# Key-key products over all four array quarters, scalar rows laid out by chunk and pair, and own inputs loaded in parts

## What was changed

The first stage's products of a tile become one call of 32 matmuls, which goes over the four pairs of row half and column half of the array; the PSUM tile `psK` has two banks, the second shared with the gates' product, and ScalarE copies both halves at one position. The calls stand at positions 3 and 4 of the next block (5 and 6 of the last), and most steps of the solve come three positions later. In the second stage the scalar rows are laid out with a partition for each chunk and pair of heads, so that three kinds times two halves are turned in six transposes of 128 columns instead of 24 of 24 rows. The loads of x go from the SP queue to ScalarE's queue. The own inputs are loaded in three steps (mask and `egq`, then `DT`, then `qk_T`), and the mask, the subtraction and the exponential go by tile over four steps.

```diff
-    POS, SCAN_LAST, KK_LAST = 8, 5, 4
+    POS, SCAN_LAST, KK, KK_LAST = 8, 5, (3, 4), (5, 6)
...
-        psAB = ph.ps("a_psAB", [P, 512])
-        psK = ph.ps("a_psK", [P, 512])
+        psK = ph.ps("a_psK", [P, 2, 512])
+        psAB = psK[:, 1]
...
+        for t in range(2 * BLOCKS):
+            b, x = (t // 2 + 1, KK[t % 2]) if t // 2 < BLOCKS - 1 else (t // 2, KK_LAST[t % 2])
+            kk_at[b, x] = t
...
-            plan = [("load_near", 4), ("load_decays", 2), ("load_betas", 6), ("kvar", 7), ("lnk", 7), ("args", 8), ("diff", 9),
+            plan = [("load_near", 6), ("load_decays", 2), ("load_betas", 6), ("kvar", 10), ("lnk", 10), ("args", 11), ("diff", 12),
...
+                if kk_before[b]:
+                    pe.wait_ge(kk_ok, kk_before[b])
...
-            def keys_keys(t, half):
+            def keys_keys(t, b):
+                a, x = t % 2, act[t // 2 % 2]
+                pe.wait_ge(silu, AT[t // 2, 2 * PAIRS - 1] + 1)
+                pe.wait_ge(ab_s, S_AB * b + 2)
+                if t:
+                    pe.wait_ge(kk_ok, t)
                 for p in range(PAIRS):
-                    for c2 in range(2):
-                        last = nc.tensor.matmul(psK[c2 * C:(c2 + 1) * C, p * C:(p + 1) * C], x[rows_e, 1, 2 * a + c2, p, :],
+                    for e, c2 in ((0, 0), (1, 1), (0, 1), (1, 0)):
+                        rows_e, at = slice(e * C, (e + 1) * C), slice(a * P + c2 * C, a * P + (c2 + 1) * C)
+                        last = nc.tensor.matmul(psK[c2 * C:(c2 + 1) * C, e, p * C:(p + 1) * C], x[rows_e, 1, 2 * a + c2, p, :],
                                                 x[rows_e, 1, 2 * a + c2, p, :], start=True, stop=True)
...
-        (rows,) = ph.overlaid(("d_rows", [SCALARS * H, s.SEQ], F32))
+        (rows,) = ph.overlaid(("d_rows", [LATE // 2 * PAIRS, 2, SCALARS, P], F32))
...
-                    eng.dma_start(there[at:at + H].rearrange("q (t n) -> q t n", n=P),
-                                  d.scalars[x, chunks].rearrange("(t c) (y b) i -> (c y) t (b i)", c=2, b=2)).then_inc(ok, 16)
+                    eng.dma_start(there[:, :, (KETR, GJ).index(x), :],
+                                  d.scalars[x, chunks].rearrange("(z c) (y b) i -> (c y) z (b i)", z=n, b=2)).then_inc(ok, 16)
...
+            def load_x(n):
+                if n >= XBUFS:
+                    e.wait_ge(prod, ends[n - XBUFS] + 1)
...
+                    e.dma_start(x[n % XBUFS][:, :, 0:m].bitcast(F32), d.xT[visits[n][0], i, :, :, 0:m]).then_inc(x_in[n % XBUFS], 16)
...
+    QUERIES, MASKED = OWN_LOAD - 2, OWN_LOAD + 3
...
+                if n == QUERIES:
+                    load_query_decays()
                 if n == OWN_LOAD:
-                    load_own()
+                    load_own_decays()
+                if n == OWN_LOAD + 2:
+                    load_own_channels()
...
-            def own_mask():
-                g.wait_ge(own_in, OWN_IN)
-                g.tensor_tensor(DT[:, :, :, :].rearrange("p n y i -> p (n y) i"), DT[:, :, :, :].rearrange("p n y i -> p (n y) i"),
-                                mask[:, :].unsqueeze(1).to_broadcast([P, OWN * H, C]), ALU.add).then_inc(g_dd, 1)
+            def own_mask(q):
+                x = DT[:, 2 * q:2 * q + 2].rearrange("p n y i -> p (n y) i")
+                g.wait_ge(egq_in, 16 * 4)
+                g.wait_ge(dt_in, 16 * 2)
+                g.tensor_tensor(x, x, mask[:, :].unsqueeze(1).to_broadcast([P, H, C]), ALU.add).then_inc(g_dd, 1)
...
-                if n == OWN_LOAD + 1:
-                    own_mask()
+                if 0 <= n - MASKED < OWN:
+                    own_mask(n - MASKED)
```

More of the change, by code:

```diff
@@ L262, in project_a @@
         kk_at = {}
[L263 to L266, removed]
+        for t in range(2 * BLOCKS):
+            b, x = (t // 2 + 1, KK[t % 2]) if t // 2 < BLOCKS - 1 else (t // 2, KK_LAST[t % 2])
+            kk_at[b, x] = t
+        kk_before = [sum(c < b for c, x in kk_at) for b in range(BLOCKS)]
         x_steps = {(b, x): [] for b in range(LAST) for x in range(POS)}
@@ L297, in project_a @@
         for n in range(SOLVED):
-            plan = [("load_near", 4), ("load_decays", 2), ("load_betas", 6), ("kvar", 7), ("lnk", 7), ("args", 8), ("diff", 9),
-                    ("scalars", 9), ("decay", 10), ("near", 11), ("start", 11)]
-            plan += [("rec", j, 12 + (j + 1) * REC_SLOTS // B) for j in range(1, B - 1)]
-            plan += [("solved", 12 + REC_SLOTS), ("store", 14 + REC_SLOTS)]
+            plan = [("load_near", 6), ("load_decays", 2), ("load_betas", 6), ("kvar", 10), ("lnk", 10), ("args", 11), ("diff", 12),
+                    ("scalars", 12), ("decay", 13), ("near", 14), ("start", 14)]
+            plan += [("rec", j, 15 + (j + 1) * REC_SLOTS // B) for j in range(1, B - 1)]
+            plan += [("solved", 15 + REC_SLOTS), ("store", 17 + REC_SLOTS)]
             for *step, at in plan:
@@ L474, in step @@
                             spill(t)
[L475 to L479, removed]
+                    if (b, x - 1) in kk_at:
+                        store_kk(kk_at[b, x - 1])
                     if x == POS - 1 and b < BLOCKS:
@@ L631, in conv_silu, with take_kk @@
                 e.activation(two, two, ACT.Silu).then_inc(silu, 2)
-            def take_kk(t, half):
-                e.wait_ge(kk_ps, 2 * t + half + 1)
+            def take_kk(t):
+                e.wait_ge(kk_ps, t + 1)
                 if t >= 2:
                     e.wait_ge(kk_out[t % 2], KK_OUT * (t // 2))
-                e.activation(kk[t % 2][:, :, :].rearrange("p (a e b) i -> p e a b i", a=2, e=2)[:, half],
-                             psK[:, 0:PAIRS * C].rearrange("p (a b i) -> p a b i", a=2, b=2), ACT.Copy).then_inc(kk_ok, 1)
+                for half in range(2):
+                    op = e.activation(kk[t % 2][:, :, :].rearrange("p (a e b) i -> p e a b i", a=2, e=2)[:, half],
+                                      psK[:, half, 0:PAIRS * C].rearrange("p (a b i) -> p a b i", a=2, b=2), ACT.Copy)
+                op.then_inc(kk_ok, 1)
             def gates(kind, q):
@@ L1076, in project_b_delta @@
     OWN_AT = 2 * T0 - OWN
+    QUERIES, MASKED = OWN_LOAD - 2, OWN_LOAD + 3
+    assert QUERIES > LATE_LOAD[1] and MASKED + 2 + OWN <= 2 * T0
     assert finished(len(units) - 1) <= OWN_AT and OWN_LOAD > LATE_LOAD[1]
@@ L1155, in project_b_delta @@
             "t_ks", "v_r", "t_vn", "s_vn", "t_ds", "v_state", "g_sgt"))
[L1156 to L1157 removed]
+        (dt_in, egq_in, qk_in, v_dd, g_dd, s_dt, s_eg, g_qd, t_own, v_nq, s_qsq, v_qss, v_floor) = (ph.sem(f"d_{k}") for k in (
+            "dt_in", "egq_in", "qk_in", "v_dd", "g_dd", "s_dt", "s_eg", "g_qd", "t_own", "v_nq", "s_qsq", "v_qss", "v_floor"))
         (t_qs, t_o, s_o, v_o, s_osq, v_oss, g_var, g_orn, g_zg, g_o1, g_out) = (ph.sem(f"d_{k}") for k in (
@@ L1228, in load_scalars @@
         def load_scalars(eng, there, chunks, ok, kinds):
+            n = there.shape[1]
             for x in kinds:
                 if x == MID:
-                    for c in range(2):
+                    for z in range(n):
                         for a in range(2):
-                            at = 2 * H + c * PAIRS
-                            eng.dma_start(there[at:at + PAIRS].rearrange("q (t a i) -> q a t i", a=2, i=C)[:, a],
-                                          d.scalars[x, chunks].rearrange("(t c) (a y) i -> c a y t i", c=2, a=2)[c, a]).then_inc(ok, 16)
-                else:
-                    at = H * (KETR, GJ).index(x)
-                    eng.dma_start(there[at:at + H].rearrange("q (t n) -> q t n", n=P),
-                                  d.scalars[x, chunks].rearrange("(t c) (y b) i -> (c y) t (b i)", c=2, b=2)).then_inc(ok, 16)
+                            each = slice(chunks.start + (chunks.stop - chunks.start) // n * z, chunks.start + (chunks.stop - chunks.start) // n * (z + 1))
+                            eng.dma_start(there[:, z, 2, a * C:(a + 1) * C], d.scalars[x, each].rearrange("c (a y) i -> a c y i", a=2)[a]).then_inc(ok, 16)
+                else:
+                    eng.dma_start(there[:, :, (KETR, GJ).index(x), :],
+                                  d.scalars[x, chunks].rearrange("(z c) (y b) i -> (c y) z (b i)", z=n, b=2)).then_inc(ok, 16)
         block = stack.enter_context(nc.Block())
@@ L1267, in load @@
                     load_UT(sp, x)
[L1269 to L1274, removed]
             def store_b(u):
@@ L1313, in load_late, with load_query_decays @@
                     sp.wait_ge(t_p, LATE_TURN[i - 1] // 2 + 2)
-                load_scalars(sp, rows_late[:, :], group_of(i), late_in, (KETR, GJ, MID))
+                load_scalars(sp, rows_late, group_of(i), late_in, (KETR, GJ, MID))
                 sp.dma_start(gt_all[:, group_of(i), :], d.gt[group_of(i)].partition_broadcast(P)).then_inc(late_in, 16)
-            def load_own():
+            def load_query_decays():
+                sp.wait_ge(l_solve_out, 32 * SOLVES)
```

(63 more changed lines are left out.)

51 lines of the change are left out of this document (21 added, 30 removed).

## The program it belongs to

```python
xn = rms_norm(h, ln_g); proj = xn @ w_in                      # q, k, v, a, b, z_a, q_b, k_b, v_b, z_b
conv = silu(causal depthwise conv of width 4 (qkv_a))
beta = sigmoid(b); g = -exp(a_log) * softplus(a + dt_bias)    # per frame and head
gc = cumsum(g) within a chunk of 64; decay = exp(gc_i - gc_j) for j <= i
kk = einsum('bhnid,bhnjd->bhnij', k, k)                       # 64 chunks, 8 heads, 64 x 64
lower = strict(beta * kk * decay) + I                         # solved per chunk
qk = einsum('bhnid,bhnjd->bhnij', q, k) * decay
step: v_new = u - w s;  o = (q e^gc) s + qk v_new;  s = s * e^gc_end + k_tail^T v_new
```

## Baseline

| what | value |
|---|---|
| time, median of 2 runs | 1463.61 us (1461.49 to 1465.72) |
| the profiled execution | 1457.64 us, span of its slowest core (core 2) 1455.9 us |
| spans of the eight cores | 1434.2 to 1455.9 us |
| busy, of core 2's span | TensorE 84%, VectorE 55%, ScalarE 43%, GpSimd 23% |
| TensorE between 608 and 640 us | 2.52 us busy of 32, DMA engines 0.66 busy |
| scalar rows of the second stage | issued at 622.88 us, last one there at 638.30 us |
| waits of the group B products (L1762) for x | 21.9 us in three waits after 690 us, the longest 17.2 us |
| between 1040 and 1066 us | TensorE 4.34 us busy of 26, DMA engines 0.95 busy |
| granted clock, 64 to 608 us | 0.90 on core 2, 0.98 on core 0 |

### One profiled run, no edit

The page is one execution under the profiler, slowest core; times in us unless marked ns, Lnnn a source line. Parts: engine busy times, 40 slices in busy tenths (PEclk is TensorE's granted clock), DMA queues, the critical chain, the costliest instruction groups (busy, mean ns, idle before and its releaser), DMA issues. The chain is left out here.

```text
span 1455.9 us, 31936 instructions; the slowest of 8 cores (1434.2 to 1455.9 us)
## 1 busy us (share of the span) xinstructions
PE 1224.9 (84%) x13017; PEld 1025.2 (70%) x13017; DVE 793.6 (55%) x1633; ACT 621.7 (43%) x1084; POOL 333.4 (23%) x430
## 2 busy tenths in 40 slices
PE   4899999899999999734998879995668756969997
PEld 3899999899898999622566556763446634657886
DVE  4544798898979794313576325741124334755322
ACT  5756767667676753403322214231122223644111
POOL 4412122213131210020544332221023631000000
PEclk9788899999999888755999779997886566989999
DMA  7323273627385837198365978988775463335210
GB/s 192 88 71 86 70 108 107 109 76 124 86 123 145 156 101 105 53 172 209 87 181 156 134 168 220 238 217 138 191 188 107 109 204 92 110 102 191 63 32 17
DMA packets 280342, 186.67 MB, mean 128 GB/s; under 512 B 195026, under 2 KB 242770, under 8 KB 275972
## 3 DMA queue, kind: packets, MB, share of 16 engines
q1 hardware_dynamic: 266500, 159.01, 47.0%
q10 hardware_dynamic: 13696, 25.62, 7.8%
HBM read 132.52 MB, written 54.21 MB: 128 GB/s over the span
## 5 line engine op out<-in xcount | busy, mean ns | idle before, releaser
L76 PE MATMUL a_psG<-a_xT_hi,a_w_hi 128*128 128x260 f32 (+1 forms) x1088 | 332.5, 306 | 20.1 <-DVE a_act L839 13.7
L78 PE MATMUL a_psG<-a_xT_hi,a_w_lo 128*128 128x260 f32 (+1 forms) x1088 | 322.5, 296 | 0.0
L77 PE MATMUL a_psG<-a_xT_lo,a_w_hi 128*128 128x260 f32 (+1 forms) x1088 | 322.1, 296 | 0.0
L839 DVE SCALAR_TENSOR_TENSOR a_act<-a_psG,a_taps,a_act 128x256 f32<-128x256 f32 x408 | 194.6, 480 | 139.6 <-ACT a_act L715 132.8
L76 PEld LDWEIGHTS a_psG<-a_xT_hi,a_w_hi 128*128 128x128 f32 x1088 | 223.4, 205 | 27.4 <-DVE a_act L839 15.5
L77 PEld LDWEIGHTS a_psG<-a_xT_lo,a_w_hi 128*128 128x128 f32 x1088 | 224.1, 206 | 0.0
L78 PEld LDWEIGHTS a_psG<-a_xT_hi,a_w_lo 128*128 128x128 f32 x1088 | 223.6, 206 | 0.0
L1509 ACT ACTIVATE d_vn<-d_psC 128x256 f32<-128x256 f32 x64 | 24.5, 383 | 288.9 <-PE d_psC L1724 288.9
L1762 PE MATMUL d_psX<-b_w_hi,b_xT_hi 128*128 128x512 f32 (+1 forms) x264 | 115.7, 438 | 21.9 <-DMA b_xT_lo<-xT 21.9
L1762 PE MATMUL d_psX<-b_w_lo,b_xT_hi 128*128 128x512 f32 (+1 forms) x264 | 115.7, 438 | 0.0
L1762 PE MATMUL d_psX<-b_w_hi,b_xT_lo 128*128 128x512 f32 (+1 forms) x264 | 114.9, 435 | 0.0
(11 more groups left out here) (377 smaller groups left out, 2511.9 us busy)
## 6 DMA issues: line engine op xcount, KB each, us to landing
d_conv_T<-qkvB SPq DMA_DIRECT2D x16, 1024.0 KB, 8.9
a_x<-in_x_prompt ACTq DMA_DIRECT2D x28, 512.0 KB, 4.1
qkvB<-a_act SPq DMA_DIRECT2D x14, 1024.0 KB, 4.1
b_xT_hi<-xT SPq DMA_DIRECT2D x24, 512.0 KB, 5.7
b_xT_lo<-xT SPq DMA_DIRECT2D x24, 512.0 KB, 7.1
b_stage<-in_w_in ACTq DMA_DIRECT2D x40, 256.0 KB, 5.7
d_krow<-krow SPq DMA_DIRECT2D x32, 256.0 KB, 9.0
rows_b<-b_rows SPq DMA_DIRECT2D x28, 256.0 KB, 5.7
```

What stands on the lines that cost most here:

```text
L76: nc.tensor.matmul(out, x_hi, w_hi, start=first, stop=False)
L77: nc.tensor.matmul(out, x_hi, w_lo, start=False, stop=False)
L78: return nc.tensor.matmul(out, x_lo, w_hi, start=False, stop=last)
L839: v.scalar_tensor_tensor(out, by_chunk(product_place(n, XN)[:, first:first + N]), taps[:, tap, g:g + 1], out, ALU.mult, ALU.add).then_inc( ...
```

## On the chip

Slower: a run takes 1.1% more time than it did.

| | kernel before | changed kernel |
|---|---|---|
| time, median | 1471.96 us (10 runs, 1458.85 to 1490.38) | 1482.96 us (11 runs, 1475.29 to 1518.02) |
| ratio | | 1.0106, 95% interval 1.0059 to 1.0152 |
| profiled execution | 1457.64 us | 1484.64 us |
| spans of the eight cores in it | 1434.2 to 1455.9 us | 1426.1 to 1482.8 us |
| last product of the first stage starts, mean of eight cores | 607.9 us | 635.8 us |

The second stage became 32 us shorter, and the first 28 us longer, on the mean of the cores. The time goes by the slowest core, and core 3 lost 43 us and won 14. The forecast was 1420 us (1398 to 1442).

A forecast was written before the change was run, and what follows sets the result against it. The prediction took the slowest cores' path as the bound, with TensorE nearly full in the first stage and idle for inputs in the second. Its terms, 13 + 5 + 4 + 22 = 44 us, took 1463.6 to 1420 us, between 1398 and 1442.

The forecast's parts named there:

- First stage, "13 us gained": First stage's key-key products: whole-tile calls save 19 us of TensorE time, VectorE takes some back, 13 us counted.
- what it no longer does comes off nearly whole: First stage, 64 to 608 us: TensorE is busy 525.31 of 544 us, so work removed from it shortens the stage.
- the 19 reckoned: First stage: a tile goes from 1.22 to about 0.80 us and loses a 0.2 us gap; 32 tiles give 19 us.
- Start of the second stage, "5 us": Second stage's start: TensorE idles 29.48 us for the scalar rows; their spread over 96 partitions was counted as 5 us.
- the 8 us in the transfer: Second stage's start: scalar rows spread over 96 partitions instead of 8 at a time should land some 8 us earlier.
- Loads of x, "net 4 us": Loads of x no longer queue behind blocked stores (21.9 us of waits in all), ScalarE pays their issue: net 4 us.
- Own inputs, "22 us": Own inputs: the mask in four parts no longer waits for the channels; 20 us of TensorE idling and 2 us half clock go.
- The rival: Own inputs' stall only moves, DMA engines full and ScalarE blocking; little more than 13 us stays, 1445 us; within 2%: chance 0.20.

## Review

### Why the prediction was wrong

It forecast 1420 us, 44 us of gain, from four terms. The kernel took 1482.96 us against 1471.96, a ratio of 1.0106 (1.0059 to 1.0152). Of the three terms of the second stage little was lost in sum, though each had the wrong size; the first stage turned a forecast gain of 13 us into a loss of 28. On the mean of the eight cores the two stages nearly cancel. The time goes by the slowest core, and core 3, the slowest after, lost 43 us in the first stage and won 14 behind it.

**The main cause: the solve's steps, moved three positions later.** The solve is the part of the first stage that inverts each chunk's triangular matrix; its steps stand between those that feed TensorE. Their move is the part of the change that the prediction put at nothing, without a reason. With that move alone, in the kernel before, the time rose by a ratio of 1.0253 (1.0159 to 1.0347), and the first stage went on to 640 us instead of 608; with the whole change it goes on to 636. With the calls over four quarters at other positions, 7 and 3, the solve one position later than before gave 1442.69 us, and three positions later 1485.39 us, the first stage going on to 623 and 657 us.

How the move costs was followed in the kernel before with that move alone. `start` of the solve, a ScalarE step that waited for nothing before, stands idle 28.1 us in six waits for the scaled key-key products (`near`) that VectorE makes. Behind it in ScalarE's written order stand the SiLU with its table load of 1.28 us, the split of x and the copy of the key-key products. TensorE can't write the next products until that copy of 0.38 us has been made, and waits 7.70 us, or 44 us in the six solves. TensorE's waits rose by 40 us on the mean of the cores and its busy time fell by 8, so the loss is waiting. With `start` one position further, clear of VectorE's scan, 28.1 became 15.8 us and the first stage ended 10 us earlier, while waits of up to 5.0 us for the SiLU took the place of the 7.70; the time's ratio of 1.0183 (1.0131 to 1.0236) isn't clearly below 1.0253. The collision with the scan is a part, and the rest was not taken apart. In the changed kernel `start` idles the same 28.1 us, but the calls stand elsewhere, and TensorE's waits before them (41 us on the mean of the cores) come in pieces of up to 4.9 us on core 2. There the path from the solve to these waits was not followed; that the move is the main cause there too is concluded from the two pairs of kernels that differ in it.

**First stage, "13 us gained": the failed step is "what it no longer does comes off nearly whole".** TensorE was busy 525.31 of 544 us, and this was read as a bound. It was a schedule without slack: the copy, the gates and the solve fitted into the time that TensorE took. The saving of TensorE time was there, and larger than said: a call of 32 products takes 0.62 us from its start to the next, just as one of 16 took 0.61, so a tile saves 0.6 us and one gap of about 0.2 us, 0.8 us in all; times 32 tiles that is an estimate of 26 us instead of the 19 reckoned. TensorE's busy time in the stage fell by 22 us on the mean of the cores, and its waits rose by 50. Even in the best arrangement tried, calls apart and solve early, the waits were 37 us more than before and the first stage ended 16 us later, with the solve itself one position later than before. A whole tile's products wait for the same SiLU as the half calls did, but also for the gates' values, which share their PSUM tile, and both halves must be copied before the next call or the next gates' product is written. Core 2 waited 15.0 us for the SiLU, 9.4 for the copy and 24.5 for the convolution. The Trainium skill, page "TensorEngine Tiling (Array Packing)", section "PSUM Bottleneck", says that tiling speeds up TensorE but not the emptying of PSUM, and that the copy may become the bottleneck. The trace agrees in its outcome, and refines it: not the copy's duration binds (0.64 us for both halves, where two copies of 0.37 to 0.39 us stood before) but its place in ScalarE's order. The table load agrees with the 1283 ns of the Trainium skill's page "ScalarE activation tables: per-element evaluation and per-set limits", section "What a function is on this engine": the rows show 1.28 us.

**Could the solve have stayed?** Not as it was. With the calls at positions 3 and 4 and the solve two positions earlier than in the changed kernel the time was 1514.38 us, since VectorE then waited 81.8 us for the load of `near`. So some move was forced by the calls' place, and its cost belongs to the change. Whether two positions would have done, instead of three, was not run.

**Start of the second stage, "5 us": under half of the 8 us in the transfer, and nearly nothing in the wait.** From issue to use the scalar rows took 11.6 us on core 2 instead of 15.4, but the wait for them went only from 29.48 to 28.54 us, because the issue came 17.3 us after the last product instead of 14.4, and a wait of 5.53 us for the solved chunks came behind it. Turning the rows is shorter (0.90 us in the first part instead of 1.90).

**Loads of x, "net 4 us": under-sized as a wait.** TensorE's wait for x went from 21.9 to 0.2 us on core 2, and from 21.4 to 2.8 on the mean of the cores; what ScalarE pays for issuing them was not isolated. **Own inputs, "22 us": the mechanism was right, the size too large.** The wait of 21.66 us (17.7 to 22.9 on the eight cores) is gone, and the mask runs in parts of 1.27 to 1.71 us. But TensorE's waits for the state fell only by 16 us in sum, and those for VectorE's other step of the recurrence rose by 6. The second stage's changes alone gave 1430.65 us, a ratio of 0.9827 (0.9726 to 0.9927), or 25 us, against 5 + 4 + 22 = 31 forecast. That this lies within the interval is in part luck: the term of x looks too small, and the two others were too large.

**The rival said that the stall only moves** and the time is 1445 us. The long stall didn't move. Neither it nor the sum had a term for the first stage's losing time, and a chance of 0.03 for slower was far too sure.

**What stays open.** In the changed kernel's profiled execution 20.0 and 21.1 us were lost on cores 2 and 3 inside product groups, where the profile shows no semaphore that is waited for, and 2.3 to 6.4 us on the six others; in one such stall ScalarE's copy of a call that had started at 302.17 us began only at 309.66, when TensorE went on. They make up some 15 of the 20 to 31 us by which the last product of the first stage comes later on these two (655.4 and 656.1 us) than on the others (624 to 636). The mean of the cores' ends fell in the profiled executions (1447.5 to 1443.4 us) while the kernel's time grew. Over eleven executions the mean of the eight spans was 1457 us, against 1437 to 1445 us for the kernel before in the three comparisons of the experiments; but there that kernel's time was 13 to 20 us shorter than in the comparison with the changed one, so this doesn't show by how much the mean core lost. Which cores end late changes from execution to execution: often two neighbours end near 1475 us while others end near 1430. With the solve's last stores moved by five positions four cores had 21 to 26 us of such stalls. The kernel before had 5.8 and 6.4 us of them on two cores, and its first stage under the changed second stage up to 10 us on a core; with the solve moved alone they are nearly absent (0 to 3 us), and all eight cores end late alike, at 1472 to 1485 us. So the main cause doesn't need them, and their own cause was not found. Nor was it shown which of the solve's steps costs the part that the scan doesn't.

### What to carry to other kernels

A busy share of 97% says that nobody waits for long now, not that time taken off this engine comes off the whole: before counting a saving, ask which copy must have emptied the place for the next call, what stands ahead of that copy in its engine's written order, and whether those steps still find their inputs. A line of a diff that only moves steps, to make room for another part of the change, is a change of its own: cost it by what it will stand next to, and time it alone. Where the time is that of the slowest of eight cores, compare the cores' stages one by one, since a loss on one pair is a loss of the whole.

### What the runs showed of the hardware

- 32 products of 64x64 over all four quarters of the array hold TensorE for 0.62 us (302.17 to 302.79), about as long as 16 over half of them (0.61), where 0.80 us had been reckoned from twice the recurrence's call of 16 (0.40 us).
- TensorE stood still for 3.5 to 7.3 us in the middle of a product group with no semaphore to wait for in the profile, four times on each of two neighbouring cores (20.0 and 21.1 us), while the six others of the same execution lost 2.3 to 6.4 us.
- After one such stall of 5.35 us core 2's granted clock was 0.50 between 310 and 314 us, the lower level of 1.2 GHz, and the same matmuls started 0.22 us apart; between 316 and 323 us it was 1.00, and they started 0.12 us apart.
- The granted clock differs between cores that run the same program in the same execution. In the kernel before, from 64 to 608 us, core 0 had 0.98 and core 2 had 0.90; TensorE was busy 502.30 and 525.31 us for as many matmuls (4690 and 4684). In another execution with the same first stage all eight cores had 0.97 or 0.98. A clock read on one core therefore says little about what an edit did to it.
